# Last feature tiles of each channel mixer block ordered by halves of the tokens, with a half-wise wait, in a hybrid retention/SSD layer

## The diff under test

In each block fb the last four steps of the first product change from up.fb.7.0.0, .0.1, .1.0, .1.1 to .0.0, .1.0, .0.1, and the last one (.1.1) follows the first token block of the second product. A dn step waits for the squares of its own half of the tokens: its c // 4 picks the last step of that half, and nth is that step's place in the list. The three order tables and their banks were made anew: in the first stages the steps T.8 to T.15 stand earlier, steps of the SSD units are reordered, and the banks differ nearly everywhere; the set of steps is the same.

```diff
 ORDER tensor, first stages (cut, banks left out)
-  ptr.0.b T.8.0 conv.P.x01.1 ptr.0.0 T.8.1 pk.0.0 pv.1.3 conv.P.x01.2 pk.0.1 dtP.1 ptr.0.1
-  pk.0.2 conv.P.x02.0 pst.0.0 T.9.0 conv.P.x02.1 T.9.1 v0.8 pk.0.3 conv.P.x02.2 pk.1.0
-  ptr.0.2 conv.P.x03.0 prs.0 pst.0.1 T.10.0 T.10.1 pk.1.1
+  ptr.0.b T.8.0 T.8.1 conv.P.x01.1 ptr.0.0 pk.0.0 pv.1.3 T.9.0 T.9.1 conv.P.x01.2 pk.0.1
+  pk.0.2 ptr.0.1 dtP.1 conv.P.x02.0 T.10.0 T.10.1 conv.P.x02.1 pst.0.0 v0.8 pk.0.3
+  conv.P.x02.2 pk.1.0 ptr.0.2 prs.0 conv.P.x03.0 T.11.0 T.11.1 pst.0.1 pk.1.1
 ...
 ORDER tensor, end of block 0 of the channel mixer (the same in blocks 1 to 3)
-  up.0.6.1.1@7 up.0.7.0.0@6 up.0.7.0.1@1 up.0.7.1.0@2 up.0.7.1.1@7 dn.0.0.0@3 dn.0.0.1@0
+  up.0.6.1.1@7 up.0.7.0.0@2 up.0.7.1.0@3 up.0.7.0.1@6 dn.0.0.0@0 up.0.7.1.1@4 dn.0.0.1@5
 ORDER vector, the same place
-  up.0.7.0.0 up.0.7.0.1 up.0.7.1.0 up.0.7.1.1 dn.0.0.0 dn.0.0.1
+  up.0.7.0.0 up.0.7.1.0 up.0.7.0.1 dn.0.0.0 up.0.7.1.1 dn.0.0.1
 ORDER scalar, the same place
-  up.0.7.0.0 up.0.7.0.1 up.0.7.1.0 up.0.7.1.1
+  up.0.7.0.0 up.0.7.1.0 up.0.7.0.1 up.0.7.1.1
 ...
         def dn(s):
             _, fb, db, c = s
             for k in range(2):
                 loaded(f"d{fb}{2 * db + k}")
-            w.wait_ge(u_ok, 32 * (fb + 1))
+            w.wait_ge(u_ok, nth[("up", fb, 7, 1, c // 4)] + 1)
             b = bank_of[s] = banks.take(s, "D")
```

More of the change, by code:

```diff
@@ L42 @@
[L42 to L96, removed]
@@ L112 @@
-        dn.3.1.5@1 dn.3.1.6@2 dn.3.1.7@7 dn.3.2.0@3 dn.3.3.0@0 dn.3.2.1@5 dn.3.3.1@4 dn.3.2.2@6 dn.3.3.2@1 dn.3.2.3@2
-        dn.3.3.3@7 dn.3.2.4@3 dn.3.3.4@0 dn.3.2.5@5 dn.3.3.5@4 dn.3.2.6@6 dn.3.3.6@1 dn.3.2.7@2 dn.3.3.7@7
+        ptr.0.b@2 T.8.0@6 T.8.1@3 conv.P.x01.1@5 ptr.0.0@7 pk.0.0@4 pv.1.3@0 T.9.0@6 T.9.1@2 conv.P.x01.2@3 pk.0.1@1
+        pk.0.2@5 ptr.0.1@4 dtP.1@0 conv.P.x02.0@6 T.10.0@2 T.10.1@3 conv.P.x02.1@1 pst.0.0@0 v0.8@5 pk.0.3@7
+        conv.P.x02.2@6 pk.1.0@2 ptr.0.2@4 prs.0@1 conv.P.x03.0@3 T.11.0@7 T.11.1@6 pst.0.1 pk.1.1@5 conv.P.x03.1@2
@@ new lines @@
+        v0.9@1 conv.P.x03.2@7 pk.1.2@3 T.12.0@4 T.12.1@6 pk.1.3@5 ptr.0.3@2 conv.P.b1.0@1 prs.1@7 pst.0.2 v0.10@3
+        conv.P.b1.1@4 T.13.0@5 T.13.1@6 conv.P.b1.2@1 pv.2.0@2 pk.2.0@3 ptr.1.b@5 conv.P.x10.0@4 T.14.0@1 T.14.1@6
+        v0.11@2 pst.0.3 conv.P.x10.1@7 pk.2.1@3 conv.P.x10.2@1 T.15.0@4 T.15.1@5 pv.2.1@6 conv.P.x11.0@2 ptr.1.0@0
+        v0.12@7 pk.2.2@3 conv.P.x11.1@1 pv.2.2@4 conv.P.x11.2@6 pk.2.3@5 ptr.1.1@0 pv.2.3@2 v0.13@7 prs.2@3 pst.1.0@1
+        pv.3.0@4 conv.P.x12.0@6 conv.P.x12.1@5 conv.P.x12.2@2 v0.14@7 pk.3.0@3 ptr.1.2@0 conv.P.x13.0@4 pst.1.1
@@ new lines @@
+        conv.P.x13.1@6 v0.15@5 pk.3.1@2 pv.3.1@7 conv.P.x13.2@3 pk.3.2@0 ptr.1.3@4 pst.1.2 conv.S.0.0@6 pv.3.2@5
+        conv.S.0.1@2 pst.1.3 pk.3.3@7 conv.S.0.2@3 pv.3.3@0 dtM.1@465 prs.3@1 conv.S.0.3@2 conv.S.0.4@7 z.0.0@3
+        conv.S.0.5@0 z.0.1@4 L.0.0.0@6 L.0.0.1@5 L.0.1.0@1 L.0.1.1@2 L.0.2.0@7 conv.S.1.0@3 Yo.0.0@0 L.0.2.1@4
+        CB.0.0@6 conv.S.1.1@0 z.0.2@6 conv.S.1.2@5 tX.0.0@1 CB.0.1@2 conv.S.1.3@7 Yd.0.0@4 tX.0.1@3 conv.S.1.4@1
+        CB.0.2@0 conv.S.1.5@5 S.0.0@4 z.1.3@3 Yo.0.1@7 L.1.3.0@6 tX.0.2@1 L.1.3.1@4 z.1.4@5 S.0.1@2 Yd.0.1@7 L.1.4.0@1
@@ new lines @@
+        L.1.4.1@0 L.1.5.0@6 conv.S.2.0@2 Yo.0.2@4 S.0.2@7 L.1.5.1@1 CB.1.3@4 Yd.0.2@0 conv.S.2.1@7 Yo.1.3@4 z.1.5@6
+        conv.S.2.2@0 tX.1.3@1 CB.1.4@2 conv.S.2.3@7 Yd.1.3@4 tX.1.4@3 conv.S.2.4@1 CB.1.5@5 z.2.6@0 S.1.3@7
+        conv.S.2.5@4 L.2.6.0@3 tX.1.5@6 Yo.1.4@1 L.2.6.1@2 Yd.1.4@5 S.1.4@7 z.2.7@6 L.2.7.0@4 L.2.7.1@1 conv.S.3.0@3
+        S.1.5@5 conv.S.3.1@2 Yo.1.5@4 Yd.1.5@7 conv.S.3.2@1 CB.2.6@3 tX.2.6@4 conv.S.3.3@2 Yo.2.6@0 CB.2.7@7
+        conv.S.3.4@5 L.3.0.0@4 conv.S.3.5@6 z.3.0@1 tX.2.7@0 L.3.0.1@2 L.3.1.0@5 z.3.1@6 S.2.6@3 Yd.2.6@4 L.3.1.1@7
@@ new lines @@
+        L.3.2.0@2 conv.S.4.0@5 Yo.2.7@0 Yd.2.7@3 L.3.2.1@4 conv.S.4.1@7 z.3.2@2 conv.S.4.2@0 Yo.3.0@3 CB.3.0@4
+        tX.3.0@5 CB.3.1@7 conv.S.4.3@1 Yd.3.0@6 tX.3.1@3 conv.S.4.4@4 CB.3.2@7 conv.S.4.5@5 S.3.0@0 z.4.3@3 Yo.3.1@1
+        L.4.3.0@6 tX.3.2@2 L.4.3.1@4 z.4.4@0 S.3.1@5 Yd.3.1@2 L.4.4.0@1 L.4.4.1@7 L.4.5.0@6 conv.S.5.0@5 Yo.3.2@4
+        S.3.2@2 L.4.5.1@1 CB.4.3@4 Yd.3.2@7 conv.S.5.1@2 Yo.4.3@4 z.4.5@6 conv.S.5.2@7 tX.4.3@1 CB.4.4@5 conv.S.5.3@2
+        Yd.4.3@4 tX.4.4@3 conv.S.5.4@1 CB.4.5@0 conv.S.5.5@7 S.4.3@2 z.5.6@4 ro.6.k.0@3 S.4.4@6 Yo.4.4@1 Yd.4.4@7
@@ new lines @@
+        L.5.6.0@2 tX.4.5@5 ro.6.k.1@0 Yo.4.5@1 L.5.6.1@6 L.5.7.0@7 L.5.7.1@2 z.5.7@5 ro.6.q.0@0 S.4.5@3 CB.5.6@6
+        ro.6.q.1@7 Yo.5.6@1 Yd.4.5@2 tX.5.6@4 CB.5.7@3 vg.6.0@6 ro.7.k.0@0 S.5.6@7 ro.7.k.1@4 ktr.6@6 Yd.5.6@2
+        ro.7.q.0@3 ro.7.q.1@5 tX.5.7@1 sc.6.0@6 vg.6.1@0 Yo.5.7@4 yy.6.0@2 st.6.0@7 vg.6.2@6 Yd.5.7@1 sc.6.1@0
+        ro.8.k.0@3 yy.6.1 ro.8.k.1@5 st.6.1@4 ktr.7@6 vg.7.3@7 sc.6.2@1 ro.8.q.0@0 st.6.2@6 ro.8.q.1@4 yy.6.2@7
+        sc.7.3@2 vg.7.4@1 st.7.3@6 vg.7.5@3 yy.7.3@5 sc.7.4@1 ro.9.k.0@2 st.7.4@0 ro.9.k.1@4 yy.7.4 mt.0.1@3 vg.8.6@1
@@ new lines @@
+        ro.9.q.0@6 sc.7.5@7 ro.9.q.1@0 yy.7.5@3 ktr.8@1 st.7.5@5 sc.8.6@7 ro.10.k.0@2 st.8.6@4 vg.8.7@1 ro.10.k.1@7
+        yy.8.6@0 mt.1.1@6 sc.8.7@1 ktr.9@5 ro.10.q.0@3 yy.8.7 vg.9.0@4 ro.10.q.1@1 sc.9.0@5 vg.9.1@6 yy.9.0@2 st.9.0@7
+        vg.9.2@4 sc.9.1@0 ro.11.k.0@1 yy.9.1 ro.11.k.1@3 mt.2.1@5 st.9.1@6 ktr.10@7 vg.10.3@0 sc.9.2@4 ro.11.q.0@7
+        yy.9.2@2 st.9.2@6 ro.11.q.1@5 sc.10.3@4 vg.10.4@0 yy.10.3@1 st.10.3@3 vg.10.5@6 sc.10.4@5 ro.12.k.0@7 yy.10.4
+        st.10.4@4 ro.12.k.1@0 mt.3.1@2 vg.11.6@3 ro.12.q.0@5 sc.10.5@6 ro.12.q.1@4 yy.10.5@1 ktr.11@2 st.10.5@3
@@ new lines @@
+        sc.11.6@6 ro.13.k.0@0 st.11.6@7 vg.11.7@2 yy.11.6@6 ro.13.k.1@4 mt.4.1@5 sc.11.7@3 ktr.12@2 ro.13.q.0@1
+        yy.11.7 ro.13.q.1@7 sc.12.0@5 sc.12.1@2 ro.14.k.0@3 ro.14.k.1@0 mt.5.1@4 ktr.13@6 sc.12.2@5 ro.14.q.0@2
+        vg.12.0@1 vg.12.1@7 yy.12.0@6 st.12.0@4 vg.12.2@1 yy.12.1 st.12.1@5 vg.13.3@7 yy.12.2@4 st.12.2@1 ro.14.q.1@5
+        sc.13.3@7 vg.13.4@6 st.13.3@0 vg.13.5@3 yy.13.3@7 sc.13.4@2 ro.15.k.0@5 yy.13.4 st.13.4@6 ro.15.k.1@1 mt.6.1@4
+        vg.14.6@3 ro.15.q.0@2 sc.13.5@0 ro.15.q.1@6 yy.13.5@7 ktr.14@4 st.13.5@3 sc.14.6@0 ro.16.k.0@1 st.14.6@5
@@ new lines @@
+        vg.14.7@4 yy.14.6@0 ro.16.k.1@2 mt.7.1@6 sc.14.7@3 ktr.15@4 ro.16.q.0@7 yy.14.7 ro.16.q.1@5 sc.15.0@6
+        sc.15.1@4 ro.17.k.0@3 ro.17.k.1@1 ktr.16@2 sc.15.2@0 ro.17.q.0@6 vg.15.0@4 vg.15.1@5 yy.15.0@7 st.15.0@2
+        vg.15.2@4 yy.15.1 st.15.1@0 vg.16.3@5 yy.15.2@2 st.15.2@4 ro.17.q.1@0 sc.16.3@5 vg.16.4@7 st.16.3@1 vg.16.5@3
+        yy.16.3@5 sc.16.4@0 st.16.4@6 sc.16.5@7 vg.17.6@4 yy.16.4 ktr.17@2 yy.16.5@3 st.16.5@0 mt.0.0@7 sc.17.6@1
+        mt.1.0@6 mt.2.0@4 st.17.6@2 vg.17.7@0 yy.17.6@1 mt.3.0@5 mt.4.0@2 sc.17.7@0 op.0.0@7 mt.5.0@0 op.1.0@3
@@ new lines @@
+        op.0.1@6 op.1.1@7 yy.17.7 op.0.2@4 op.1.2@5 op.0.3@2 op.1.3@3 op.0.4@0 op.1.4@6 mt.6.0@7 mt.7.0@1 op.0.5@4
+        op.0.6@5 op.0.7@2 op.1.5@3 op.1.6@0 op.1.7@6 op.2.0@7 op.3.0@1 op.2.1@4 op.3.1@5 op.2.2@2 T2.0.0@3 T2.0.1@0
+        op.3.2@6 T2.1.0@7 T2.1.1@1 op.2.3@4 op.3.3@5 op.2.4@2 T2.2.0@3 T2.2.1@6 op.3.4@0 op.2.5@7 T2.3.0@4 T2.3.1@5
+        op.3.5@1 op.2.6@2 T2.4.0@3 T2.4.1@0 op.3.6@6 up.0.0.0.0@7 T2.5.0@4 T2.5.1@1 op.2.7@5 op.3.7@2 T2.6.0@3
+        T2.6.1@6 up.0.0.1.0@0 up.0.1.0.0@4 T2.7.0@5 T2.7.1@1 up.0.1.1.0@7 up.0.0.0.1@2 up.0.0.1.1@3 up.0.1.0.1@6
@@ new lines @@
+        up.0.1.1.1@0 up.0.2.0.0@4 up.0.2.0.1@5 up.0.2.1.0@1 up.0.2.1.1@7 up.0.3.0.0@2 up.0.3.0.1@3 up.0.3.1.0@6
+        up.0.3.1.1@0 up.0.4.0.0@4 up.0.4.0.1@5 up.0.4.1.0@1 up.0.4.1.1@7 up.0.5.0.0@2 up.0.5.0.1@3 up.0.5.1.0@6
+        up.0.5.1.1@0 up.0.6.0.0@4 up.0.6.0.1@5 up.0.6.1.0@1 up.0.6.1.1@7 up.0.7.0.0@2 up.0.7.1.0@3 up.0.7.0.1@6
+        dn.0.0.0@0 up.0.7.1.1@4 dn.0.0.1@5 dn.0.0.2@1 dn.0.0.3@7 dn.0.0.4@2 dn.0.0.5@3 dn.0.0.6@6 dn.0.0.7@0
+        dn.0.1.0@4 dn.0.1.1@5 dn.0.1.2@1 dn.0.1.3@7 dn.0.1.4@2 dn.0.1.5@3 dn.0.1.6@6 dn.0.1.7@0 dn.0.2.0@4 dn.0.2.1@5
@@ new lines @@
+        dn.0.2.2@1 dn.0.2.3@7 dn.0.2.4@2 dn.0.2.5@3 dn.0.2.6@6 dn.0.2.7@0 dn.0.3.0@4 dn.0.3.1@5 dn.0.3.2@1 dn.0.3.3@7
+        dn.0.3.4@2 dn.0.3.5@3 dn.0.3.6@6 dn.0.3.7@0 up.1.0.0.0@4 up.1.0.0.1@5 up.1.0.1.0@1 up.1.0.1.1@7 up.1.1.0.0@2
+        up.1.1.0.1@3 up.1.1.1.0@6 up.1.1.1.1@0 up.1.2.0.0@4 up.1.2.0.1@5 up.1.2.1.0@1 up.1.2.1.1@7 up.1.3.0.0@2
+        up.1.3.0.1@3 up.1.3.1.0@6 up.1.3.1.1@0 up.1.4.0.0@4 up.1.4.0.1@5 up.1.4.1.0@1 up.1.4.1.1@7 up.1.5.0.0@2
+        up.1.5.0.1@3 up.1.5.1.0@6 up.1.5.1.1@0 up.1.6.0.0@4 up.1.6.0.1@5 up.1.6.1.0@1 up.1.6.1.1@7 up.1.7.0.0@2
@@ new lines @@
+        up.1.7.1.0@3 up.1.7.0.1@6 dn.1.0.0@0 up.1.7.1.1@4 dn.1.0.1@5 dn.1.0.2@1 dn.1.0.3@7 dn.1.0.4@2 dn.1.0.5@3
+        dn.1.0.6@6 dn.1.0.7@0 dn.1.1.0@4 dn.1.1.1@5 dn.1.1.2@1 dn.1.1.3@7 dn.1.1.4@2 dn.1.1.5@3 dn.1.1.6@6 dn.1.1.7@0
+        dn.1.2.0@4 dn.1.2.1@5 dn.1.2.2@1 dn.1.2.3@7 dn.1.2.4@2 dn.1.2.5@3 dn.1.2.6@6 dn.1.2.7@0 dn.1.3.0@4 dn.1.3.1@5
+        dn.1.3.2@1 dn.1.3.3@7 dn.1.3.4@2 dn.1.3.5@3 dn.1.3.6@6 dn.1.3.7@0 up.2.0.0.0@4 up.2.0.0.1@5 up.2.0.1.0@1
```

(44 more changed lines are left out.)

130 lines of the change are left out of this document (57 added, 73 removed).

## What the kernel has to compute

```python
D_MODEL, D_FF = 2048, 8192
def reference(x, ...):
    h = x
    h = h + hybrid_mixer(rmsnorm(h, norm_mix_w), ...)      # projections, retention, conv + SSD, output projection
    h = h + squared_relu_mlp(rmsnorm(h, norm_mlp_w), w_up, w_down)
    return rmsnorm(h, norm_final_w)

def squared_relu_mlp(h, w_up, w_down):
    u = jax.nn.relu(jnp.einsum('bsd,df->bsf', h, w_up))
    return jnp.einsum('bsf,fd->bsd', u * u, w_down)
```

## The kernel as it stood

| | |
|---|---|
| time, median of 3 runs | 1707.45 us (1707.38 to 1708.25) |
| time of the profiled execution | 1709.34 us |
| its span on the slowest core (core 6) | 1707.8 us |
| spans of the 8 cores | 1697.6 to 1707.8 us |
| granted TensorE clock, mean by core | 0.992 to 0.998 |
| PE busy | 1655.8 us (97%) |
| DVE busy | 726.7 us (43%) |
| ACT busy | 417.0 us (24%) |
| share of PE in the chain that ended last | 95% |

### Its profile

The page is one execution under the profiler, slowest core; times in us unless marked ns, Lnnn a source line. Parts: engine busy times, 40 slices in busy tenths (PEclk is TensorE's granted clock), DMA queues, the critical chain, the costliest instruction groups (busy, mean ns, idle before and its releaser), DMA issues.

```text
span 1707.8 us, 26029 instructions; the slowest of 8 cores (1697.6 to 1707.8 us)
## 1 busy us (share of the span) xinstructions
PE 1655.8 (97%) x9898; PEld 916.8 (54%) x9898; DVE 726.7 (43%) x1432; ACT 417.0 (24%) x843; POOL 65.3 (4%) x127
## 2 busy tenths in 40 slices
...
DMA packets 23002, 154.99 MB, mean 91 GB/s; under 512 B 2560, under 2 KB 2688, under 8 KB 5600
## 3 DMA queue, kind: packets, MB, share of 16 engines
...
## 4 chain that ended last, share of the span: by engine, by line
PE 95%; DMA 2%; DVE 1%; ACT 1%; issue 1%; DVEq 0%; ACTq 0%; POOL 0%; SPq 0%; POOLq 0%
PE psum L995 26%; PE psum L1009 26%; PE psum L706 9%; PE psum L858 7%; PE psum L970 6%; PE psum L660 6%; PE psum L892 5%; PE psum L805 3%; PE psum L651 2%; DMA arena<-w_out 1%; PE psum L639 1%; PE psum L887 1%; DMA arena<-cst 1%; PE psum L775 0%; PE psum L983 0%
## 5 line engine op out<-in xcount | busy, mean ns | idle before, releaser
L1009 PE MATMUL psum<-arena 128*128 128x512 bf16 x2048 | 444.4, 380 | 7.5 <-DVE arena L1714 7.5
L995 PE MATMUL psum<-arena 128*128 128x512 bf16 x2048 | 443.0, 379 | 0.0
L1009 PEld LDWEIGHTS psum<-arena 128*128 128x128 bf16 x2048 | 200.5, 98 | 251.4 <-issue 11.7
L995 PEld LDWEIGHTS psum<-arena 128*128 128x128 bf16 x2048 | 200.3, 98 | 241.2
L1287 ACT ACTIVATE arena<-psum 128x512 f32<-128x512 f32 x128 | 76.5, 597 | 709.4 <-PE psum L995 701.7
L1714 DVE TENSOR_TENSOR arena<-arena 128x512 bf16<-128x512 f32 x128 | 88.5, 692 | 346.1 <-ACT arena L1287 346.1
L1726 DVE TENSOR_TENSOR arena<-arena,psum 128x512 f32<-128x512 f32 x128 | 87.9, 687 | 325.9 <-PE psum L1009 325.9
L706 PE MATMUL psum<-arena 128*128 128x388 bf16 (+1 forms) x1056 | 164.1, 309 | 0.0
L706 PEld LDWEIGHTS psum<-arena 128*128 128x128 bf16 x1056 | 100.9, 97 | 49.5
L970 PE MATMUL psum<-arena 128*128 128x512 bf16 x512 | 114.8, 385 | 4.3 <-DMA arena<-w_out 4.1
L858 PE MATMUL psum<-arena 128*128 128x384 bf16 (+1 forms) x768 | 118.2, 308 | 0.0
...
## 6 DMA issues: line engine op xcount, KB each, us to landing
arena<-w_up POOLq DMA_DIRECT2D x32, 1024.0 KB, 10.5
...
arena<-w_k POOLq DMA_DIRECT2D x8, 1024.0 KB, 12.1
arena<-w_out POOLq DMA_DIRECT2D x8, 1024.0 KB, 12.2
...
```

The costliest lines, as they stand in the source:

```text
L995: m = t.matmul(bank(b), lhsT=W(name)[:, dc, f * 128:(f + 1) * 128], rhs=hnT[:, dc, half * 512:(half + 1) * 512], start=dc == 0, stop=dc == 15)
L1009: m = t.matmul(bank(b), lhsT=uT[:, fc, c * 128:(c + 1) * 128], rhs=W(f"d{fb}{db * 2 + fc // 8}")[:, fc % 8, :], start=fc == 0, stop=fc == 15)
```

## A guess before measuring

The prediction took TensorE, busy at full granted clock around the change, to set the end, so only removed idle time pays. 1707.45 - 7.5 (waits) + 0.5 (earlier transposes) = 1700.5 us, range 1694 to 1705.

## On the chip

The kernel now needs 0.56% less time.

The changed kernel takes 1698.84 us against 1708.1 us before (medians, both kernels run in turn); the ratio of the two is 0.9944 with a 95% interval of 0.9929 to 0.9958. On 1708.1 us that makes it faster by 9.6 us, with 7.2 to 12.1 us as the interval; the medians differ by 9.3 us. One execution of each kernel fell in a slower state of the chip (1950.07 and 1764.71 us), and the ratio leaves these two out. The forecast was 1700.5 us.

A forecast was written before the change was run, and what follows sets the result against it.

The forecast's parts named there:

- all four waits vanish: At each mixer block's second product, TensorE's opening wait for the last square goes: four times, 7.5 us in all.
- a chain of 1.8 us: End of the first product: ReLU and square idle TensorE 1.80 us; about 3.5 us of other-half work would cover it.
- the late release of the weight slot: In the mixer, the last tile's weight slot comes free one token block (3.5 us) later; given no cost.
- the rebuilt tables: First stages: transposes of the main tokens' x move earlier, work unchanged; a loss of 0 to 3 us, 0.5 likeliest.
- The forecast's way to a slower kernel: First stages: early transposes wait for x rows; half of 21.6 us lost against 7.5 gained, about 1711 us; slower 0.06.
- the 7.5 us of the waits: Mixer: listed TensorE idle before the four second products, taken as the gain, since only removed idle time pays.
- the forecast's sum: Whole kernel: 1707.45 us, less 7.5 for the waits, plus 0.5 for the earlier transposes, gives 1700.5 us.
- the forecast's start: Whole kernel before the change: 1707.45 us, the time from which the predicted gain and loss were counted.

## Review

### Why the forecast held, and which term was too small

**The main cause.** The kernel became 9.6 us faster because TensorE no longer stands still before the second product of each of the four mixer blocks. Before, that product waited for all 32 squares of its block, and from the last matmul of the first product through its ReLU (0.60 us) and square (0.69 us), hand-overs included, TensorE stood for 1.80 us (2.15 us in block 1). Now it waits for 30 of the 32, which are all squares of its own half of the tokens. With the wait alone changed and every order table left as it was (31 squares are then waited for), the kernel took 1699.37 us against 1708.97 us for the kernel before, and the whole change took 1698.84 us. In the old order one tile of the other half already stood between the last square that is needed and the second product, so the swap of the tiles was not needed for this. From its first to its last matmul the mixer took 901.6 to 903.3 us before, depending on the core, and takes 893.2 to 893.5 us now.

**Right: all four waits vanish.** The forecast said that a whole tile of the other half (3.5 us) covers a chain of 1.8 us. The trace after has no wait there; in the first block the needed square ends 1.75 us before the product starts.

**Right: the late release of the weight slot costs nothing.** The slot with the first product's last weights comes free one token block later, and in block 0 the next load into it is issued 3.4 us later, counted from the start of the mixer (917.50 - 793.3 against 914.87 - 794.1). Neither kernel has a DMA wait of TensorE in the mixer.

**Within the noise: the rebuilt tables.** The forecast gave the new order of the first stages a loss of 0 to 3 us, 0.5 likeliest. With the mixer's end put back and only the tables new, the kernel took 1708.83 us, a ratio of 1.0001 with an interval of 0.9991 to 1.0011, so 0.5 us can be neither confirmed nor ruled out. The forecast's way to a slower kernel, transposes that reach TensorE before their rows of x are there, did not happen: between 43 and 213 us TensorE is busy for 170.00 of 170 us, as before. It priced this by 21.6 us of waits that it took for those transposes' own, and misread them: they are two waits before 30 us, at rows of the prefix, which the change does not touch.

**Mis-sized: the 7.5 us of the waits.** The forecast took the idle time in the list of waits as the whole price of a wait ("only removed PE idle time pays"). The mixer, first to last matmul, gave 8.9 us on the mean of the cores and 9.9 us on the slowest. Two terms were left out.

- The overlap of matmuls: start to start, a tile of 16 takes 3.46 us in the stream, and the wait lengthens it by more than the idle time shown. Taking the waits away by the one line shortened the stretches from the first matmul of a block to the first of its second product by 1.96, 2.31, 1.95 and 1.95 us, 8.2 us together, for 7.5 us of listed idle. The difference is 0.16 us a wait. It equals what the profile counts of a last matmul beyond its turn: 379 ns are shown for one, and the next starts after 216 ns when nothing stops it.
- The clock: in the kernel before, the granted clock fell to half behind one wait (2.15 us long, block 1) on three of eight cores, the slowest among them, and cost each 1.6 to 1.7 us. The forecast read full clock from a window of 705 us, over which so short a fall rounds away. With the waits stretched to about 4.2 us it fell behind all 32 (four blocks, eight cores), and 9.2 us of added wait cost 15.9 us of time. The Trainium skill's page TensorE: Matmul & The Clock Gate, section What's actually happening, says that the array's default state is the throttled one at 1.2 GHz and that activity releases it to 2.4 GHz. The trace agrees in that idle time came before each fall in the mixer; the lowest of the windows shown behind a stretched wait has 0.50, half of the 1.00 elsewhere.

8.2 us for the four joints and 1.7 us for the clock are the 9.9 us of the slowest core in the profiled execution. With 9.9 us for the 7.5 us the forecast's sum would have been 1707.45 - 9.9 + 0.5 = 1698.05 us, against a measured 1698.84 us. From the 1708.1 us that the kernel before took in turn with the changed one, 0.65 us above the forecast's start, it would be 1698.7 us. That it comes so close is in part luck: the four waits cost 9.9 us on a core whose clock falls in the mixer and 8.2 us on one whose clock does not, and the record does not show for every execution which of the two its slowest core was.
